# Bias masks written by transfers, four weight panels moved into the first feed-forward product, and one part of the next product split earlier

### Which function is being tuned?

```python
def adaln(cvec, w, b):                                  # six vectors per layer from the conditioning
    return jnp.split(jax.nn.silu(cvec) @ w + b, 6, axis=-1)

# neighbourhood attention: a relative bias, and -1e30 outside a window of 16 columns of the 64-wide grid
valid = (kc >= cstart[..., None]) & (kc < cstart[..., None] + NA_COLS)
bias = jnp.where(valid[None, None, :, :, None, :], bias, NEG_INF)

# dense feed-forward of layer 0, on h (384 x 1024)
(jax.nn.silu(h @ ff_w1) * (h @ ff_w3)) @ ff_w2          # ff_w1, ff_w3: 1024 x 2816; ff_w2: 2816 x 1024
```

### Which lines change?

**Masks.** The 64 `affine_select` go. GpSimd fills `shear` with -1e30 by one transfer, waits for it, and then writes the table into it by 21 transfers that carry only the columns inside the window, in runs of 16 numbers (64 bytes) in place of 64 numbers. The four reads into `bias` stay where they are; VectorE waits for them directly.

**Panels.** `mod` 12 to 15 leave the attention loop. They are multiplied in the `up` loop after the column blocks 3, 5, 7 and 9, and a new group `G_DENSE` turns and adds them at blocks 12 and 13. In the attention loop the panels 4 to 11 now come in turns 0, 3, 6, 9, 12, 14, 16 and 18. The ring's slots are written out: while the `up` loop runs, `mod` panels have slot 2 and the `up` panels alternate between slots 1 and 0. From `down` on each panel has the slot that it had.

**Split.** `split_down(0)` moves into the `up` loop ahead of the last block, and TensorE's wait for all 22 products ahead of `down` goes.

**Blanks.** They wait for `up_done` at 4, the end of column block 3.

```diff
         def panel_slot(i):
-            return (2, 0, 2, 0)[i] if i < 4 else i % RING
+            return slots_[i]
+
+        def before_in_slot(i):
+            return max(j for j in range(i) if panel_slot(j) == panel_slot(i))
...
-        panels += [mod_panel(m) for m in range(4, 16)]
+        panels += [mod_panel(m) for m in range(4, 12)]
...
+        for j in range(KF // 2):
+            panels.append((("up", j), [("lo256", cut(I["ff_w1"][0], 256 * j, 256)),
+                                       ("hi256", cut(I["ff_w3"][0], 256 * j, 256))]))
+            m = 12 if j == 1 else 10 + j
+            if j == 1 or 3 <= j < 6:
+                panels.append(mod_panel(m))
...
+        slots_ += [2 if key[0] == "mod" else 1 - key[1] % 2 for key, _ in panels[20:35]]
...
-        MOD_GROUPS = [(m, m + 1) for m in range(4)] + [(4, 16), (16, 22), (22, 24)]
+        MOD_GROUPS = [(m, m + 1) for m in range(4)] + [(4, 12), (12, 16), (16, 22), (22, 24)]
...
-            return 4 + i // 2 if i % 2 == 0 and i < 24 else None
+            return {0: 4, 3: 5, 6: 6, 9: 7, 12: 8, 14: 9, 16: 10, 18: 11}.get(i)
...
             for i in range(5, NP0):
-                sp_.wait_ge(*released(i - RING))
+                sp_.wait_ge(*released(before_in_slot(i)))
                 load(i)
...
-            for k_ in range(7):
-                pool.dma_start(shear[:, :, k_, :],
...
+            pool.memset(barred, NEG).then_inc(zeroed, 1)
+            pool.wait_ge(zeroed, 5)
+            pool.dma_start(shear.rearrange("h c r k -> (h c r k)").rearrange("(p n c) -> p n c", p=P, c=256),
+                          barred.unsqueeze(1).to_broadcast([P, 7, 256])).then_inc(bias_in, 16)
+            pool.wait_ge(bias_in, 16)
+            for c0_, n_, step, at_, at_step in ((0, 8, -1, 0, 0), (8, 49, 0, 0, 1), (57, 7, -1, 48, 0)):
+                row = 7 * GRID_W
+                for k_ in range(7):
...
+            pool.wait_ge(bias_in, 16 * 22)
...
-                    then(pool.affine_select(out=lo[:, qh], in_=lo[:, qh], compare_op=ALU.is_ge, fill=NEG,
...
-            pool.wait_ge(ot_dve, 4)
+            pool.wait_ge(up_done, 4)
             for dst in (routed[:, :], answered[OVER_AT - 2 * P:N_SLOTS, :]):
...
             for f in range(KF):
...
+                if f == KF - 1:
+                    split_down(0)
...
+                if f in (3, 5, 7, 9):
+                    mod_mm(12 + (f - 3) // 2)
+                if f == 12:
+                    mod_turn(G_DENSE)
             pe.wait_ge(gb_kept, 4)
-            pe.wait_ge(prod_ready, KF)
...
                             if h == 0 and t == 1:
                                 dve.wait_ge(zeroed, 6)
+                                dve.wait_ge(bias_in, 16 * (22 + 4))
```

More of the change, by code:

```diff
@@ L364, in trunk_step @@
         panels += [last_panels[0], mod_panel(23), last_panels[1]]
+        slots_ = [2, 0, 2, 0] + [1, 2, 0] * 4 + [1, 2] + [0, 2]
+        slots_ += [2 if key[0] == "mod" else 1 - key[1] % 2 for key, _ in panels[20:35]]
+        slots_ += [(2, 0, 1)[n % 3] for n in range(len(panels) - 35)]
         UP, DOWN = 8, KE // 4
@@ L389, in low_half, with high_half @@
             return ring_r[:, panel_slot(i), HALF * h:HALF * h + HALF]
+        def high_half(i, h, whi):
+            what, j = panels[i][0]
+            return whi[(2 * (j if what == "up" else j + KF // 2) + h) % WHI]
         def parts_of(i, h, whi, k):
-            return (whi[(2 * i + h) % WHI].rearrange("p (k n) -> p k n", k=k),
+            return (high_half(i, h, whi).rearrange("p (k n) -> p k n", k=k),
                     low_half(i, h).rearrange("p (k n) -> p k n", k=k))
@@ L605, in mod_bank @@
         def mod_bank(m):
-            return (7, 5, 2, 2)[m] if m < 4 else 7 if m < 16 else 3
+            return (7, 5, 2, 2)[m] if m < 4 else 7 if m < 12 else 3
         def turn_bank(m):
             return (4, 4, 3, 3)[m]
-        MOD_GROUPS = [(m, m + 1) for m in range(4)] + [(4, 16), (16, 22), (22, 24)]
-        G_ATTENTION, G_MEMORY, G_LAST = 4, 5, 6
+        MOD_GROUPS = [(m, m + 1) for m in range(4)] + [(4, 12), (12, 16), (16, 22), (22, 24)]
+        G_ATTENTION, G_DENSE, G_MEMORY, G_LAST = 4, 5, 6, 7
         def group_of(m):
@@ L819, in _ @@
             pool.dma_start(vb[:, 3, :], I["cache_b_v"][0, 0].rearrange("s h e -> s (h e)")).then_inc(even_in, 16)
-            for k_ in range(7):
-                pool.dma_start(shear[:, :, k_, :],
-                              bass.AP(tensor=I["b_rpb"].tensor, offset=(k_ + 4) * 31 + 15,
-                                      ap=[[465, B_HEADS], [-1, GRID_W], [1, GRID_W]])).then_inc(bias_in, 16)
-            pool.wait_ge(bias_in, 16 * 7)
+            barred = pts[:, 3, 0:256]
+            pool.memset(barred, NEG).then_inc(zeroed, 1)
[6 more added lines that the diff above has]
+                for k_ in range(7):
+                    pool.dma_start(bass.AP(tensor=shear.tensor, offset=c0_ * row + k_ * GRID_W + at_,
+                                           ap=[[GRID_W * row, B_HEADS], [row + at_step, n_], [1, 16]]),
+                                  bass.AP(tensor=I["b_rpb"].tensor, offset=(k_ + 4) * 31 + 15 + at_ - (c0_ if not at_step else 8),
+                                          ap=[[465, B_HEADS], [step, n_], [1, 16]])).then_inc(bias_in, 16)
+            pool.wait_ge(bias_in, 16 * 22)
             pool.dma_start(wg[:, :, :], cut(I["w_in_odd"][0], 2048, 16)).then_inc(odd_in, 16)
@@ L850, in _ @@
             pool.memset(bias[:, :, :, 256:384], 0.0).then_inc(zeroed, 1)
-            pool.wait_ge(zeroed, 5)
+            pool.wait_ge(zeroed, 6)
             for q in range(2):
@@ L992, in split_up @@
                 for h in range(2):
[L993 removed]
+                    act.activation(high_half(i, h, whi_dense), panel_half(i, h), ACT.Copy).then_inc(whi_ready, 1)
             def split_down(j):
@@ L1221, in _ @@
                                        accum_out=lsum[:, j:j + 1]).then_inc(exp_done, 1)
-                if i == NU - 1:
+                if i == 21:
                     act.wait_ge(roped, 8)
@@ L1271, in _ @@
                     keep_gate(1, 1)
+                if f == 11:
+                    keep_mod(G_DENSE)
                 if f >= KF - F_RING:
                     hidden_hi(f - KF + F_RING)
-            split_down(0)
             split_down(1)
@@ L1928, in _ @@
                     weigh_values(i - 3)
-                if i == NU:
+                if i == 22:
                     mod_turn(G_ATTENTION)
@@ L2674, in _ @@
                     scale_head_even(i - 21)
-            add_group(G_ATTENTION)
+                if i == 23:
+                    add_group(G_ATTENTION)
             low_head(0, 0)
@@ L2702, in _ @@
                 dve.tensor_tensor(actt[:, f, :], silt[:, f % 2, :], bank[7][:, 0:T], ALU.mult).then_inc(prod_ready, 1)
+                if f == 13:
+                    add_group(G_DENSE)
                 if f >= KF - F_RING:
```

10 lines of the change are left out of this document (4 added, 6 removed).

### Where does the old version spend its time?

The page is one execution under the profiler, slowest core; times in us unless marked ns, Lnnn a source line. Parts: engine busy times, 40 slices in busy tenths (PEclk is TensorE's granted clock), DMA queues, the critical chain, the costliest instruction groups (busy, mean ns, idle before and its releaser), DMA issues.

```text
span 1440.9 us, 18579 instructions
## 1 busy us (share of the span) xinstructions
PE 1349.9 (94%) x7178; PEld 1060.7 (74%) x7178; DVE 870.9 (60%) x1168; ACT 738.9 (51%) x961; POOL 98.8 (7%) x170
## 2 busy tenths in 40 slices
PE   7999789899999998999989899999999998899996
PEld 3997347799998877987557776667877734688884
DVE  2534676533334436789675795456966603979796
ACT  3532466622223326596264576445865403768674
POOL 0402420000000000200000200001000000000001
PEclk9999899999999999999999999999999999999998
DMA  9933997633343323323862698658997799999993
GB/s 352 306 137 120 362 372 278 212 117 117 125 149 135 108 97 117 122 83 117 295 246 107 264 400 302 231 209 298 401 324 283 264 399 409 410 384 407 377 375 132
DMA packets 132235, 358.17 MB, mean 249 GB/s; under 512 B 6236, under 2 KB 30200, under 8 KB 132024
## 3 DMA queue, kind: packets, MB, share of 16 engines
q1 hardware_dynamic: 120440, 321.53, 60.9%
q0 software_dynamic: 9344, 32.26, 6.5%
q10 hardware_dynamic: 2368, 3.23, 0.6%
HBM read 335.35 MB, written 22.55 MB: 248 GB/s over the span
## 4 chain that ended last, share of the span: by engine, by line
PE 76%; DVE 10%; DMA 5%; ACT 4%; issue 2%; POOL 2%; SPq 1%; POOLq 0%; DVEq 0%; ACTq 0%
PE bank L2313 30%; PE bank L1964 12%; PE bank L1719 7%; PE bank L1975 6%; PE bank L2261 6%; PE bank L1769 4%; PE bank L1716 3%; DMA ring<-in_moe_w_dram 2%; DMA arena<-shear 1%; DMA ring<-in_mod_w_dram 1%; DVE arena L2767 1%; DVE ring_parts L2468 1%; PE bank L2201 1%; DVE ring_parts L3007 1%; POOL arena L866 1%
## 5 line engine op out<-in xcount | busy, mean ns | idle before, releaser
L2313 PE MATMUL bank<-arena_parts 128*128 128x512 f32 x1072 | 263.3, 392 | 4.7 <-ACT arena_parts L1463 2.6
L3007 DVE TENSOR_TENSOR ring_parts<-ring,arena_parts 128x2048 fp32r<-128x2048 f32 x85 | 192.4, 2286 | 79.5 <-PE bank L2261 43.9
L2313 PEld LDWEIGHTS bank<-arena_parts 128*128 128x128 f32 x1072 | 199.3, 188 | 54.5 <-issue 11.6
L1463 ACT ACTIVATE arena_parts<-ring 128x2048 fp32r<-128x2048 f32 x85 | 161.6, 1917 | 29.7 <-DMA ring<-in_moe_w_dram 24.0
L2313 PE MATMUL bank<-ring_parts,arena_parts 128*128 128x512 f32 x504 | 135.2, 390 | 2.9 <-DVE ring_parts L3007 2.9
L1964 PE MATMUL bank<-ht_parts,arena_parts 128*128 128x384 f32 x352 | 118.3, 336 | 0.9 <-DVE xn_parts L2479 0.8
L1964 PE MATMUL bank<-ht_parts,ring_parts 128*128 128x384 f32 x352 | 117.6, 334 | 0.0
L1964 PE MATMUL bank<-xn_parts,arena_parts 128*128 128x384 f32 x352 | 117.6, 334 | 0.0
L2313 PEld LDWEIGHTS bank<-ring_parts,arena_parts 128*128 128x128 f32 x504 | 94.4, 188 | 23.8 <-DVE ring_parts L3007 4.2
L2702 DVE TENSOR_TENSOR arena<-arena,bank 128x384 f32<-128x384 f32 x22 | 12.2, 554 | 123.6 <-PE bank L1964 123.6
L1719 PE MATMUL bank<-ht_parts,ring_parts 128*128 128x384 f32 x256 | 85.7, 335 | 0.0
(11 more groups left out here) (501 smaller groups left out, 2635.6 us busy)
## 6 DMA issues: line engine op xcount, KB each, us to landing
ring<-in_moe_w_dram SPq DMA_DIRECT2D x144, 1024.0 KB, 7.1
ring<-in_mod_w_dram SPq DMA_DIRECT2D x24, 2048.0 KB, 12.4
arena<-in_moe_w_dram SPq DMA_DIRECT2D x48, 1024.0 KB, 7.0
ring<-in_ff_w_dram SPq DMA_DIRECT2D x23, 1024.0 KB, 7.8
ring<-in_w_in_odd_dram SPq DMA_DIRECT2D x6, 2048.0 KB, 8.5
ring<-in_w_in_even_dram SPq DMA_DIRECT2D x5, 2048.0 KB, 10.8
ring<-in_ff_w_dram SPq DMA_DIRECT2D x5, 2048.0 KB, 7.8
routed<-cst POOLq DMA_DIRECT2D x1, 7168.0 KB, 23.4
```

Source lines behind the costliest of these rows:

```text
L1463: act.activation(whi_moe[high_at(w, n_)], e_half(j, h), ACT.Copy).then_inc(whi_ready, 1)
L2313: ins = pe.matmul(bank[base + b][:, :], lhs[:, c_, :], rhs[:, k, 512 * b:512 * b + 512], start=(first and h == 0 and k == 0 and n_ == 0), ...
L3007: dve.tensor_tensor(e_half(j, h, low=True), e_half(j, h), whi_moe[high_at(w, 2 * j + h)], ALU.subtract).then_inc(wlo_ready, 1)
```

### How long did it take before?

| engine | busy us | share of the span |
|---|---|---|
| TensorE (PE) | 1349.9 | 94% |
| VectorE (DVE) | 870.9 | 60% |
| ScalarE (ACT) | 738.9 | 51% |
| GpSimd (POOL) | 98.8 | 7% |

### What was predicted before the run?

TensorE was taken to bound the `up` loop, and full DMA engines much of the attention loop. Terms -13.5 + 8.4 + 28 + 1.7 - 3.6 = +21.0 us on the profiled 1442.5 gave 1463.5, taken as 1463; range 1440 to 1475.

### Did it help?

The changed kernel takes 1454.7 us (median of 7 runs, 1451.85 to 1456.91); the kernel before takes 1447.15 us in 7 runs. The medians are 7.55 us apart. 1463 was forecast, with a range of 1440 to 1475. The profiled execution took 1453.77 us, its span is 1452.2.

The account below looks back on a forecast made before the run.

Parts of the forecast that it names:

- Attention loop, -13.5: Attention loop: earlier `mod` 7 turn 9.7, fewer panels 0.4, masks 1.9, late turns 0.9, `mod_turn` 0.6; 13.5 us less.
- Filling `shear`, 0: GpSimd's fill and 21 transfers: end 15 to 25 us later, hidden by idle time, cost 0.
- Four panels, +8.4: `up` loop: four `mod` panels at 1.85 us each and 1.0 for the turn, 8.4 us more.
- Blanks, +28 and +1.7: `up` loop: blanks delay `mod` 13, so TensorE waits 28 us; the slow product behind it adds 1.7.
- `up` 3 lands at about T + 32: `up` loop: sharing with the blanks, `up` 3 lands some 32 us after T, the end of block 3.
- I am wrong if `up` 3 lands within 12 us of its issue: `up` loop: the prediction's mark of failure, `up` 3 landing within 12 us, or else a gap at each panel.
- 29.2 us of its first part: `up` loop: time for 2073 packets of `up` 3 to pair one to one with blanks, at 71 pairs per us.
- rival A: `up` loop: blanks and panels share by bytes, or panels get ahead; price 0 to 6 us, total 1434 to 1440; chance 0.18.
- `up` 4: no second wait: `up` loop: `up` 4, behind `mod` 13, lands about T + 52, is wanted at T + 66, so nothing waits.
- T + 27.2: `up` loop: `mod` 13 landing before T + 18.5 + 8.7 or so makes the program faster than before.
- Split, -3.6: Between `up` and `down`: the early split removes TensorE's gap, 3.6 us less.
- rival C: `up` loop: two slots make TensorE wait at panels even without blanks; at most +4 us, no chance of its own.

Follow-up runs that it names:

- blanks back: Changed kernel with its blanks written in their old place, behind the fourth attention output part (`ot_dve` at 4): 1436.28 us, ratio 0.994 to the kernel before.
- the two experiments on the masks: Kernel before with only the masks written by transfers: 1443.58 us; changed kernel with blanks in their old place and masks by GpSimd's 64 instructions: 1451.64 us.

### Why was the prediction right in sign and too high by 8 us?

**Attention loop, -13.5: measured -13.6.** The wait of 1 to 2 us for `mod` 7 in turn 9 was 1.97. It landed 19.4 us after its issue (19.0 before). Turn 10 opened at 166.37, which is 9.6 us sooner counted from that issue, 9.7 forecast. That the sum came out within 0.1 us is luck: with the same loop and the blanks elsewhere the stretch was 12.1 us shorter than before (blanks back) and about 14 (one block earlier, and after all `mod` panels). The mask wait went, and panels 8 to 11 were just in time. What the sum of terms hid is that they are not additive: 9.7 for the landing and 1.9 for the masks read as if either could be had alone, and the two experiments on the masks show 2.9 us for the one and nothing for the other.

**Filling `shear`, 0: nothing measured.** GpSimd was through with the 21 transfers at 78.93 us (63.74 before), 15 us later, the near end of "15 to 25", and then idled 38.45 us up to 124.45. The 1.6 us by which the changed kernel was late at 43 us were the same 1.6 us at 134, so the fill cost the products beside it nothing.

**Four panels, +8.4: +9.1.** The turn took 0.79 us, not the 1.0 of the sum, and 0.9 more goes where the run of equal products is cut into pieces, which was not in the sum.

**Blanks, +28 and +1.7: +14.4 and +3.0.** This is the step that failed, at "`up` 3 lands at about T + 32". It landed 10.0 us after its issue. By the prediction's own mark ("I am wrong if `up` 3 lands within 12 us of its issue") this step was wrong. The sharing of one packet to one held; the 29.2 us of its first part did not come, because the prediction let both queues begin at T and gave 3 us of delay to the panels only. The blanks were issued 1.5 us behind `up` 3 and their first packets came 6 us after that, enough for `up` 3 to get through. The prediction had such a head start only as a reason for rival A, and did not price it in the forecast. Before, on idle engines, the same transfer was issued at 228.22 us and its first packets moved 2.3 us later. In the experiment where the blanks were under way first, `up` 3 shared from its first packet and one long wait came, as forecast. From there "`up` 4: no second wait" fell too: the blanks that `up` 3 had not paired with were left for `up` 4, and `mod` 14, of which the prediction did not speak, stood behind it for 7.4 us more. Rival A, with nothing to 6 us instead of 29.7, was not what happened either, as the packets went one to one once both queues moved. The mark set for it does not tell them apart: `mod` 13 landed at 324.16, which is T + 25.7 with T at 298.45, before the T + 27.2 that was to decide for A. With 17.4 us the cost lies between the forecast and A.

The page "DMA: Bandwidth & Descriptors" of the Trainium skill (section "Queues, rings and completion order") has each DMA engine go round its queues with work, a packet of each in turn. The trace agrees, 547 packets to 546 and 1949 to 1948. The rule begins where a queue has work at the engine, and that was not the moment of issue. The prediction also took from the Trainium skill (same page, section "Latency and other measured facts") that weighting of queues does not work, "so nothing would favour the panels". That does not follow from it: the Trainium skill marks this as reported and says in the same row that strict priority works. No run here shows either; what speaks against a favoured queue is the equal counts.

A second error in the same sum: blanks and `up` packets were taken to pair at 71 per us, from the sum of their times apart; they paired at 1949 / 24 = 81. For `mod` the 61 came to 547 / 8 = 68. Two kinds of packets side by side went 12 to 14% faster than one behind the other. With the rates of the trace and the two queues at once the forecast wait would have been 23 us: 2073 / 81 + 775 / 68 + 1.5 + 3 - 18.5. By this estimate some 5 us of the error are the rates, and the other 8.6, down to 14.4, the head start. The sum's 5.9 us for the moving of an `up` panel does not come out of the earlier trace rows either, which give 38 x 0.528 / 3 = 6.7; that is 0.8 us.

**Split, -3.6: -3.6 to -5.2,** by whether the clock fell behind the gap.

**Ring of two slots (rival C): nothing.** The margin of 3.6 us held with no blanks beside it; with them the loop stopped at each of the three places tried, ahead of `up` 3, behind it and after the `mod` panels.

With the measured terms the sum is -13.6 + 9.1 + 17.4 - 3.6 - 1.6 = +7.7 us, where +21.0 was forecast. The profiled executions are 11.3 us apart; the other 3.6 are the 1.6 ahead of the changed work and the 1.9 behind it, rounded. The error of the change is thus about 13 us, and only 8 of it show in the time: the forecast started from an execution of 1442.5 us, 4.7 under the median of 1447.15. The measured 1454.7 lies just under the forecast's own 1455 to 1470 and inside the stated range because that was drawn down to 1440 for part of rival A, so the agreement in the time is better than that in the mechanism.

### What carries over to other kernels?

A large transfer that nobody waits for is free only where the transfers beside it have slack. Compare what a load may take (how far ahead its slot comes free) with what it takes when every one of its small packets waits for a large one: here 12.5 us against 24, and it cost 17 us where three slots made it cost nothing. When two waits lie one behind the other on the same path, price their removal as a pair, and try each alone before counting on either. When several transfers start at about the same time, don't take the issue for the start: who gets its packets out first decides which load is late.

### What did the runs show of the hardware that was not expected?

- A transfer issued beside a load that fills the DMA engines moved its first packets late: about 6 us for the blanks of the changed kernel (issued 300.01, 2 packets up to 306), over 5 where they were issued behind `up` 6 (issued 356.26, first packets between 361 and 362), against 2.3 us on idle engines (before) and 2.1 or more in the kernel with the blanks one block earlier (issued 291.92, none up to 294). In that kernel, where the blanks ran first, `up` 3 was issued at 298.7 and its packets appeared from 302 to 304. The `shear` reads of the changed kernel, issued at 140.0 beside the loads of panels, had their first packets between 144 and 145 us. What makes the delay was not settled; no run takes it apart.
- Packets of two queues side by side took less time than the sum of their times apart: 81 pairs per us of 4 KB and 1 KB, against 71.
- Behind the same gap of 3.6 us TensorE's granted clock from 465 to 468 us was 0.72 in one execution, 0.52 in another and 1.00 in a third. The 324 products that followed took 75.07, 75.34 and 73.72 us.
